# One buffer of high parts becomes a slot of the weight ring, and the split of weights runs two steps ahead instead of three

## The chip, the cores and the metric

The kernel runs on the 8 cores of one Trainium2 chip. Every core runs the same program on its own 64 of the 512 tokens and reads all weights itself. The metric is the device time in microseconds (us) of the slowest core. Each core has five engines with queues of their own, which are in order: TensorE (PE, matmuls), VectorE (DVE), ScalarE (ACT), GpSimd (POOL) and SyncE (SP, which here only issues DMAs). They meet through semaphores. Data moves from HBM to on-chip memory (SBUF) by DMA; matmul results land in accumulator banks (PSUM).

## The reference, cut to what matters

One decoder layer in float32: two token mixers side by side (sparse attention with three branches, and a gated MLP over chunks), cross-attention to 256 memory tokens, and a SwiGLU feed-forward net.

```python
h = rmsnorm(x, norm_mix_g)
q, kv, nsa_g, u, v, merge_g = split(h @ w_in)          # kv: six K/V streams
o_a = nsa_attention(q, compressed, selected, window, sigmoid(nsa_g))
o_b = spatial_gating(gelu(u), gelu(v), ...)
g = sigmoid(merge_g)
x = x + (g[0] * (o_a @ w_proj_a) + g[1] * (o_b @ w_proj_b)) @ w_mix_out
mk, mv = split(rmsnorm(mem, norm_mem_g) @ w_mkv)
x = x + cross_attention(rmsnorm(x, norm_cross_g) @ w_mq, mk, mv) @ w_mo
gt, up = split(rmsnorm(x, norm_ffn_g) @ w_ffn_in)
x = x + (silu(gt) * up) @ w_ffn_out
return rmsnorm(x, norm_final_g)
```

## The kernel before

**Granules.** All weights come as a stream of 254 granules of 1 MB (128 partitions x 2048 float32). `plan()` writes their order out by hand (L51): `kv` granules (the K/V streams, over all 512 tokens) spread among `v`, `q`, `u` and `merge` granules; then `pb`, `pa`; then `mem` granules (keys and values of the memory, 256 tokens wide) spread among `mix` and `mq`; then `mo`, and `gt`, `up`, `out` of the feed-forward net. A granule's place in the list is its step s. In this text kv4 is the fifth `kv` granule, and mem3 the fourth of the eight `mem` ones. Two steps (`memx`) bring memory tokens instead of weights.

**The split.** A float32 weight is used as two parts that TensorE takes at a higher rate. ScalarE copies the granule in a rounded type (`round_granule`, L730: the high part), VectorE subtracts it from the granule in place (`rest_of_granule`, L914: the low part), and TensorE multiplies with both: 8 matmuls for a small granule (L485, L486), 48 for a `kv` or `mem` one (L509 to L511). The low part lies in the granule's own slot of the ring; the high part lies in one of `HI_SLOTS` buffers of 8 KB per partition.

**The queues.** Each engine runs one loop over the steps. At the end of step s ScalarE and VectorE split granule s + `AHEAD`; ahead of that, in the same step, stands all other work that the tables give to that step: scaling a finished `kv` result (`kv_src`, L975 to L978, for kv0 to kv3, at the step after the granule's or later), scaling a `mem` result (`mk` and `mv_t`, L1107 and L1111, at the granule's own step), updating the residual (L1136 to L935, three steps behind a block's last granule), attention's maxima, copies and roots. The result instructions wait for TensorE to end the granule, and what stands behind them on their engine waits with them. The rounding of a granule waits for its landing and until TensorE has used the granule that last had the same high buffer, `HI_SLOTS` granules back (L728).

**The ring.** `place_granules` (L133) gives each granule the slot that was freed longest ago, and SP issues the load when TensorE has used the slot's last owner (L423). There are `SLOTS` slots at first; `MORE` slots come out of the normalised input's space behind the last `kv` granule, one out of the attention output's behind `mix`'s start, and `LAST_MORE` out of the memory tokens' space behind mem7. So around mem6 and mem7 ten slots are in use, and the load of `up0.1`, step 127, takes the slot that mem7 is to free, while `up0.0` takes mem6's; from there on fourteen are in use.

```python
422  elif prev is not None:
423      sp.wait_ge(used, USED[prev])
...
726  act.wait_ge(landed[SLOT[s]], 16 * TURN[s])
728  act.wait_ge(used, USED[SPLIT_STEP[i - HI_SLOTS]])
...
894  round_granule(s + AHEAD)
1160 rest_of_granule(s + AHEAD)
```

Of the kernel before, what the change touches and what calls it, by code (L numbers as in the profile page):

```python
# [116 lines left out]
KV0 = [STEP["kv", n, 0] for n in range(12)]  # L117
KV_LAST = KV0[-1]
MEM_LAST = STEP["mem", 7, 0]
SLOTS, MORE, LAST_MORE = 5, 4, 4  # L120
RING = SLOTS + MORE + 1 + LAST_MORE
FROM_H, FROM_OUTPUT, FROM_MEMORY = KV_LAST + SLOTS, STEP["mix", 0, 0] + SLOTS + MORE, MEM_LAST + SLOTS + MORE + 1
FIRST_USE = list(range(SLOTS)) + [FROM_H + i for i in range(MORE)] + [FROM_OUTPUT] + [FROM_MEMORY + i for i in range(LAST_MORE)]
# [25 lines left out]

place_granules()  # L150
BETWEEN_LAST = max(s for s in range(TO_MEMX) if SLOT[s] == BETWEEN)
AHEAD, HI_SLOTS = 3, 4

TILES = GROUPS * 2

# [45 lines left out]
def build(nc):  # L201
# [19 lines left out]
    with ExitStack() as ctx:  # L221
# [172 lines left out]
        def parts(s):  # L394

            size = 2048 // PARTS[s]
            return [slice(size * i, size * i + size) for i in range(PARTS[s])]
# [6 lines left out]
        with nc.Block() as block:  # L404
# [316 lines left out]
            def _(act):  # L721
                def round_granule(s):
                    if s >= len(GRAN) or s not in SPLIT:
                        return
                    i = SPLIT[s]
                    act.wait_ge(landed[SLOT[s]], 16 * TURN[s])
                    if i >= HI_SLOTS:
                        act.wait_ge(used, USED[SPLIT_STEP[i - HI_SLOTS]])  # L728
                    for part in parts(s):
                        act.activation(hi[i % HI_SLOTS][:, part], raw[SLOT[s]][:, part], ACT.Copy).then_inc(hi_done, 1)  # L730
# [6 lines left out]
                def square_x(i):  # L737

                    act.wait_ge(h_lo_done, 4 * i + 4)
                    act.activation(x_all[:, 4 * i:4 * i + 4], x_all[:, 4 * i:4 * i + 4], ACT.Square).then_inc(x_squared, 1)  # L740
# [13 lines left out]
                    act.dma_start(dst[:], src).then_inc(const_landed, 16)  # L754
                square_x(0)
                square_x(1)
                round_granule(2)
                square_x(2)
                square_x(3)

# [138 lines left out]
            def _(dve):  # L899
# [8 lines left out]
                def rest_of_granule(s):  # L908
                    if s >= len(GRAN) or s not in SPLIT:
                        return  # L910
                    i = SPLIT[s]
                    for n, part in enumerate(parts(s)):
                        dve.wait_ge(hi_done, SPLIT_BEFORE[s] + n + 1)
                        dve.tensor_tensor(lo[SLOT[s]][:, part], raw[SLOT[s]][:, part], hi[i % HI_SLOTS][:, part].bitcast(F32), ALU.subtract).then_inc(lo_done, 1)  # L914
# [26 lines left out]
                def add_squares(i):  # L941

                    dve.wait_ge(x_squared, i + 1)
                    n = chain(dve.tensor_tensor(x_all[:, 0:4], x_all[:, 0:4], x_all[:, 4 * i:4 * i + 4], ALU.add))
                    dve.wait_ge(dve_chain, n)
# [4 lines left out]
                    rest_of_x(k)  # L950
                rest_of_granule(1)
                add_squares(1)
                rest_of_granule(2)
                add_squares(2)
                add_squares(3)
                n = chain(dve.tensor_tensor(x_all[:, 0:2], x_all[:, 0:2], x_all[:, 2:4], ALU.add))
# [340 lines left out]
```

## Time and profile before

| | before |
|---|---|
| time, median of 3 runs (lowest to highest) | 923.83 us (923.31 to 924.41) |
| time of the profiled execution | 934.17 us |
| span of its slowest core (of all cores) | 932.1 us (914.7 to 932.1) |
| TensorE, VectorE, ScalarE busy | 784.6, 694.9, 586.6 us (84%, 75%, 63%) |
| read from HBM | 272.78 MB |
| a load of `w_kv`, `w_merge`, `w_out`: issue to landing, median | 7.7, 10.5, 34.1 us |

The span runs from a core's first to its last instruction. Busy shares are means over stages with different limits; matmuls overlap, so a busy TensorE is not TensorE at its peak. A row that says "idle before, released by" names what ended an engine's wait.

### The profile page before, as it was taken

How to read it: one execution, taken by the hardware profiler on the slowest of the kernel's cores; microseconds unless marked ns; L12 is line 12 of the kernel's file. 1: busy time of each engine (PE TensorE's matmuls, PEld its weight loads, DVE VectorE, ACT ScalarE, POOL GpSimd, SP SyncE). 2: the span in 40 equal slices, each digit the busy share in tenths (PEclk: the TensorE clock that was granted, in tenths of full speed). 3: DMA queues.
4: the chain of work that ended last, by engine and by line, in shares of the span. 5: the costliest groups of instructions: out<-in, count | busy, mean ns of one | idle time of the engine just before them, and what ended most of it. 6: DMA issues, size and time to landing. Idle time of an engine off the chain costs nothing.

```text
span 932.1 us, 9919 instructions; the slowest of 8 cores (914.7 to 932.1 us)
## 1 busy us (share of the span) xinstructions
PE 784.6 (84%) x3884; PEld 622.2 (67%) x3884; DVE 694.9 (75%) x571; ACT 586.6 (63%) x483; POOL 58.3 (6%) x57
## 2 busy tenths in 40 slices
PE   3898999998999999699999898877776867767775
PEld 3677888876776778488897786655555645555554
DVE  4869833367666787998976899877777777877776
ACT  5854434255566765975756697766666666666674
POOL 0123004000000039000000000000000000000000
PEclk9999999999999999899999999999999999999999
DMA  9886686879887987799999899999999999999991
GB/s 273 288 257 213 179 224 169 258 246 281 279 295 226 337 299 231 257 332 337 334 339 339 284 336 340 343 331 335 343 343 336 337 331 344 338 335 337 333 343 75
DMA packets 38782, 273.96 MB, mean 294 GB/s; under 512 B 4432, under 2 KB 4944, under 8 KB 5712
## 3 DMA queue, kind: packets, MB, share of 16 engines
q1 hardware_dynamic: 37440, 271.14, 88.9%
q10 hardware_dynamic: 1296, 2.18, 0.8%
q8 instruction: 32, 0.52, 0.2%
q14 instruction: 14, 0.11, 0.0%
HBM read 272.78 MB, written 0.52 MB: 293 GB/s over the span
## 4 chain that ended last, share of the span: by engine, by line
PE 39%; DMA 38%; DVE 13%; ACT 7%; issue 2%; SPq 0%; ACTq 0%
DMA raw<-w_out 12%; DMA raw<-w_gt 11%; DVE lo L914 9%; DMA raw<-w_up 7%; PE banks L485 7%; DMA raw<-w_kv 6%; PE banks L486 6%; PE banks L509 5%; ACT hi L730 5%; PE banks L511 5%; PE banks L510 5%; PE banks L522 2%; PE banks L671 2%; PE banks L573 1%; DMA raw<-w_u 1%
## 5 line engine op out<-in xcount | busy, mean ns | idle before, releaser
L914 DVE TENSOR_TENSOR lo<-raw,hi 128x2048 fp32r<-128x2048 f32 (+1 forms) x257 | 570.0, 2234 | 185.3 <-ACT hi L730 184.4
L730 ACT ACTIVATE hi<-raw 128x2048 fp32r<-128x2048 f32 (+1 forms) x257 | 472.7, 1852 | 244.7 <-DMA raw<-w_out 46.4
L485 PE MATMUL banks<-hi,st_b 128*128 128x512 f32 x416 | 170.5, 410 | 55.9 <-DVE lo L914 40.4
L486 PE MATMUL banks<-lo,st_b 128*128 128x512 f32 x416 | 164.0, 394 | 0.0
L485 PEld LDWEIGHTS banks<-hi,st_b 128*128 128x128 f32 x416 | 78.5, 189 | 93.7 <-issue 73.1
L485 PE MATMUL banks<-hi,ff_st 128*128 128x512 f32 x176 | 73.2, 416 | 37.3 <-DVE lo L914 17.7
L509 PE MATMUL banks<-h_hi,hi 128*128 128x512 f32 x192 | 76.6, 399 | 24.3 <-DVE h_lo L918 14.2
L485 PE MATMUL banks<-hi,st_a 128*128 128x512 f32 x208 | 85.4, 410 | 9.7 <-DVE lo L914 8.8
L486 PEld LDWEIGHTS banks<-lo,st_b 128*128 128x128 f32 x416 | 78.7, 189 | 14.0
L486 PE MATMUL banks<-lo,st_a 128*128 128x512 f32 x208 | 82.7, 398 | 0.0
L510 PE MATMUL banks<-h_lo,hi 128*128 128x512 f32 x192 | 75.5, 393 | 0.0
L511 PE MATMUL banks<-h_hi,lo 128*128 128x512 f32 x192 | 75.5, 393 | 0.0
L485 PEld LDWEIGHTS banks<-hi,ff_st 128*128 128x128 f32 x176 | 33.4, 190 | 57.9 <-issue 47.6
L486 PE MATMUL banks<-lo,ff_st 128*128 128x512 f32 x176 | 70.0, 398 | 0.0
L522 PEld LDWEIGHTS banks<-const_sb,sb 128*128 128x128 f32 x440 | 56.7, 193 | 13.3 <-ACT sb L791 5.6
L509 PEld LDWEIGHTS banks<-h_hi,hi 128*128 128x128 f32 x192 | 36.7, 191 | 34.7 <-issue 27.0
L522 PE MATMUL banks<-const_sb,sb 128*128 128x64 f32 x440 | 56.9, 272 | 3.4 <-ACT sb L791 2.6
L485 PEld LDWEIGHTS banks<-hi,st_a 128*128 128x128 f32 x208 | 39.8, 191 | 20.8 <-issue 12.1
L486 PEld LDWEIGHTS banks<-lo,st_a 128*128 128x128 f32 x208 | 39.9, 192 | 7.5
L511 PEld LDWEIGHTS banks<-h_hi,lo 128*128 128x128 f32 x192 | 36.5, 190 | 7.8
L510 PEld LDWEIGHTS banks<-h_lo,hi 128*128 128x128 f32 x192 | 36.7, 191 | 7.3
L486 PEld LDWEIGHTS banks<-lo,ff_st 128*128 128x128 f32 x176 | 33.6, 191 | 5.9
(198 smaller groups left out, 838.6 us busy)
## 6 DMA issues: line engine op xcount, KB each, us to landing
raw<-w_gt SPq DMA_DIRECT2D x44, 1024.0 KB, 33.1
raw<-w_up SPq DMA_DIRECT2D x44, 1024.0 KB, 33.2
raw<-w_out SPq DMA_DIRECT2D x44, 1024.0 KB, 34.1
raw<-w_merge SPq DMA_DIRECT2D x32, 1024.0 KB, 10.5
raw<-w_mix SPq DMA_DIRECT2D x16, 1024.0 KB, 13.2
raw<-w_kv SPq DMA_DIRECT2D x12, 1024.0 KB, 7.7
raw<-w_v SPq DMA_DIRECT2D x8, 1024.0 KB, 9.8
raw<-w_q SPq DMA_DIRECT2D x8, 1024.0 KB, 9.3
```

Source lines behind the costliest of these rows:

```text
L485: pe.matmul(acc((name, j)), st, w_hi[:, 512 * i:512 * i + 512], start=k == 0, stop=False)
L486: mm = pe.matmul(acc((name, j)), st, w_lo[:, 512 * i:512 * i + 512], start=False, stop=k == kn - 1)
L509: pe.matmul(dst, a, b_hi[:, k], start=k == 0, stop=False)
L510: pe.matmul(dst, a, b_lo[:, k], start=False, stop=False)
L511: mm = pe.matmul(dst, b, b_hi[:, k], start=False, stop=k == DK - 1)
L522: mm = pe.matmul(summed(b)[:, OWN * i:OWN * i + OWN], sb[j % 2][:, P * i:P * i + P], ii, start=True, stop=True)
L573: mm = pe.matmul(bank[6 + j % 2][:, 128:128 + P], raw[SLOT[s]][:, P * k:P * k + P], blocks[:, k].rearrange("p g n -> p (g n)"), start=k == ...
L671: mm = pe.matmul(bank[7][:, HD * (1 + b):HD * (2 + b)], pt[:, T * b + P * c:T * b + P * c + P], vals[b][:, c, d], start=c == 0, stop=c == 3)
L730: act.activation(hi[i % HI_SLOTS][:, part], raw[SLOT[s]][:, part], ACT.Copy).then_inc(hi_done, 1)
L914: dve.tensor_tensor(lo[SLOT[s]][:, part], raw[SLOT[s]][:, part], hi[i % HI_SLOTS][:, part].bitcast(F32), ALU.subtract).then_inc(lo_done, 1)
```

## The change

The ring has six slots at first instead of five (so eleven around mem7, and fifteen at the end), there are three high buffers instead of four, and ScalarE and VectorE split granule s + 2 in step s instead of s + 3. The memory in use is the same. In the prologue the split of granule 2 is taken out, since step 0 now does it.

```diff
--- before.py
+++ after.py
@@ -117,7 +117,7 @@
 KV0 = [STEP["kv", n, 0] for n in range(12)]
 KV_LAST = KV0[-1]
 MEM_LAST = STEP["mem", 7, 0]
-SLOTS, MORE, LAST_MORE = 5, 4, 4
+SLOTS, MORE, LAST_MORE = 6, 4, 4
 RING = SLOTS + MORE + 1 + LAST_MORE
 FROM_H, FROM_OUTPUT, FROM_MEMORY = KV_LAST + SLOTS, STEP["mix", 0, 0] + SLOTS + MORE, MEM_LAST + SLOTS + MORE + 1
 FIRST_USE = list(range(SLOTS)) + [FROM_H + i for i in range(MORE)] + [FROM_OUTPUT] + [FROM_MEMORY + i for i in range(LAST_MORE)]
@@ -149,7 +149,7 @@
 
 place_granules()
 BETWEEN_LAST = max(s for s in range(TO_MEMX) if SLOT[s] == BETWEEN)
-AHEAD, HI_SLOTS = 3, 4
+AHEAD, HI_SLOTS = 2, 3
 
 TILES = GROUPS * 2
 
@@ -754,7 +754,6 @@
                     act.dma_start(dst[:], src).then_inc(const_landed, 16)
                 square_x(0)
                 square_x(1)
-                round_granule(2)
                 square_x(2)
                 square_x(3)
 
@@ -950,7 +949,6 @@
                     rest_of_x(k)
                 rest_of_granule(1)
                 add_squares(1)
-                rest_of_granule(2)
                 add_squares(2)
                 add_squares(3)
                 n = chain(dve.tensor_tensor(x_all[:, 0:2], x_all[:, 0:2], x_all[:, 2:4], ALU.add))
```

On VectorE between the reads of mem2 and mem3. The kernel before, where the number after `lo` names the slot and `lo_72` is mem3's own low part:

```order
L1107 TENSOR_TENSOR mk<-banks,rstd_bc 128x256
L914 TENSOR_TENSOR lo_63<-raw_49,hi_78 128x2048
L914 TENSOR_TENSOR lo_71<-raw_57,hi_79 128x2048
L1136 TENSOR_TENSOR x_res<-x_res,banks 128x256
L1142 TENSOR_TENSOR x_gain<-x_res,cols_sb 128x256
L933 CAST st_a<-x_gain 128x4x64
L935 TENSOR_TENSOR st_a<-x_gain,st_a 128x4x64
L914 TENSOR_TENSOR lo_72<-raw_58,hi_80 128x2048
L914 TENSOR_TENSOR lo_65<-raw_51,hi_77 128x2048
L914 TENSOR_TENSOR lo_66<-raw_52,hi_78 128x2048
L1107 TENSOR_TENSOR mk<-banks,rstd_bc 128x256
```

The kernel after, where mem3 lies in another slot and its own low part is `lo_69`:

```order
L1105 TENSOR_TENSOR mk<-banks,rstd_bc 128x256
L913 TENSOR_TENSOR lo_66<-raw_51,hi_81 128x2048
L913 TENSOR_TENSOR lo_67<-raw_52,hi_79 128x2048
L1134 TENSOR_TENSOR x_res<-x_res,banks 128x256
L1140 TENSOR_TENSOR x_gain<-x_res,cols_sb 128x256
L932 CAST st_a<-x_gain 128x4x64
L934 TENSOR_TENSOR st_a<-x_gain,st_a 128x4x64
L913 TENSOR_TENSOR lo_68<-raw_53,hi_80 128x2048
L913 TENSOR_TENSOR lo_69<-raw_54,hi_81 128x2048
L913 TENSOR_TENSOR lo_74<-raw_59,hi_79 128x2048
L1105 TENSOR_TENSOR mk<-banks,rstd_bc 128x256
```

Before, mem3's low part is the third one behind the first `mk` row; after, it is the fourth. What stands between it and the second `mk` row goes from two low parts to one.

On VectorE behind the layer norm of v, at the eight reads of kv3. The kernel before, where `lo_64` is kv4's low part and `lo_65` that of the first q granule behind it:

```order
L914 TENSOR_TENSOR lo_64<-raw_50,hi_77 128x2048
L975 TENSOR_TENSOR kv_src_87<-banks,rstd_bc 64x512
L976 TENSOR_TENSOR kv_src_87<-banks,rstd_bc 64x511
L977 TENSOR_TENSOR kv_src_87<-banks,rstd_bc 64x16
L978 TENSOR_TENSOR kv_src_87<-banks,rstd_bc 64x16
L975 TENSOR_TENSOR kv_src_87<-banks,rstd_bc 64x512
L976 TENSOR_TENSOR kv_src_87<-banks,rstd_bc 64x511
L977 TENSOR_TENSOR kv_src_87<-banks,rstd_bc 64x16
L978 TENSOR_TENSOR kv_src_87<-banks,rstd_bc 64x16
L914 TENSOR_TENSOR lo_65<-raw_51,hi_78 128x2048
```

The kernel after, where kv4's low part is `lo_68` and `lo_67` is that of the q granule ahead of it:

```order
L913 TENSOR_TENSOR lo_67<-raw_52,hi_79 128x2048
L973 TENSOR_TENSOR kv_src_88<-banks,rstd_bc 64x512
L974 TENSOR_TENSOR kv_src_88<-banks,rstd_bc 64x511
L975 TENSOR_TENSOR kv_src_88<-banks,rstd_bc 64x16
L976 TENSOR_TENSOR kv_src_88<-banks,rstd_bc 64x16
L973 TENSOR_TENSOR kv_src_88<-banks,rstd_bc 64x512
L974 TENSOR_TENSOR kv_src_88<-banks,rstd_bc 64x511
L975 TENSOR_TENSOR kv_src_88<-banks,rstd_bc 64x16
L976 TENSOR_TENSOR kv_src_88<-banks,rstd_bc 64x16
L913 TENSOR_TENSOR lo_68<-raw_53,hi_80 128x2048
```

kv4's low part has moved from ahead of the eight `kv_src` rows, which wait for kv3 to end, to behind them.

## Rows read from the trace of the kernel before

**Rows 1.** The page: span, and the share of the DMA engines in 40 equal slices.
```profile
span 932.1 us, 9919 instructions; the slowest of 8 cores (914.7 to 932.1 us)
...
DMA  9886686879887987799999899999999999999991
```

**Rows 2.** Busy times by stretch: PE, PEld, DVE, ACT, POOL, granted clock, DMA share, GB/s.
```profile
400.00:425.00 25.00, 25.00 (x166) 22.71 (x164) 23.93 (x22) 18.17 (x14) 0.00 (x0) 1.00 0.99 334
...
450.00:475.00 25.00, 24.98 (x150) 21.71 (x149) 22.92 (x19) 18.02 (x14) 0.00 (x0) 1.00 1.00 339
...
650.00:675.00 25.00, 18.92 (x85) 14.09 (x85) 20.06 (x14) 16.71 (x11) 0.00 (x0) 1.00 1.00 343
```

**Rows 3.** Who waited for whom, whole span: total us, times, longest.
```profile
ACT hi L730 <- DMA raw<-w_out: 46.4, 43, 2.2
```

**Rows 4.** Busy times by stretch around 515 us, and SyncE's issues in order of time.
```profile
512.00:515.00 3.00, 3.00 (x28) 3.00 (x28) 1.05 (x2) 0.38 (x1) 0.00 (x0) 1.00 0.54 227
515.00:518.00 3.00, 1.90 (x13) 1.56 (x12) 2.00 (x2) 2.02 (x3) 0.00 (x0) 1.00 0.71 197
...
507.37 7.85 SPq L424 DMA_DIRECT2D raw<-w_up  x4
```

**Rows 5.** Order of time, VectorE: start us, us, instruction, count, idle before.
```profile
440.57 0.42 DVE L1107 TENSOR_TENSOR mk<-banks,rstd_bc 128x256 f32<-128x256 f32 x1 [1.76 <-PE banks L511]
440.92 4.48 DVE L914 TENSOR_TENSOR lo<-raw,hi 128x2048 fp32r<-128x2048 f32 x2
445.32 0.41 DVE L1136 TENSOR_TENSOR x_res<-x_res,banks 128x256 f32<-128x256 f32 x1
...
446.89 6.69 DVE L914 TENSOR_TENSOR lo<-raw,hi 128x2048 fp32r<-128x2048 f32 x3
455.45 0.42 DVE L1107 TENSOR_TENSOR mk<-banks,rstd_bc 128x256 f32<-128x256 f32 x1 [1.87 <-PE banks L511]
```

**Rows 6.** Who TensorE waited for, 400 to 500 us.
```profile
PE banks L509 <- DVE lo L914: 0.2, 1, 0.2
```

**Rows 7.** Order of time, ScalarE, and busy times by stretch, 372 to 400 us.
```profile
374.01 3.30 ACT L871 ACTIVATE m_hi<-raw,cols_sb 128x256 fp32r<-128x256 f32 x8
...
372.00:390.00 18.00, 11.19 (x49) 8.54 (x49) 16.34 (x21) 17.97 (x25) 0.47 (x1) 0.88 0.71 231
390.00:400.00 10.00, 8.07 (x27) 6.30 (x26) 10.00 (x12) 6.14 (x6) 0.00 (x0) 0.70 1.01 327
```

**Rows 8.** Instructions that touch the weight slots: ns least/median/most, first and last start.
```profile
L730 ACT ACTIVATE hi<-raw x257: 613/1913/1927, 9.0 to 918.5; 128x2048 fp32r<-128x2048 f32 x123, 128x512 fp32r<-128x512 f32 x6
L914 DVE TENSOR_TENSOR lo<-raw,hi x257: 684/2292/3121, 9.7 to 920.4; 128x2048 fp32r<-128x2048 f32 x123, 128x512 fp32r<-128x512 f32 x6
```

**Rows 9.** Order of time, VectorE, 89 to 104 us.
```profile
89.91 1.29 DVE L995 BATCH_NORM_STATS2 bn<-v_tok 128x6 f32<-128x512 f32 x2
...
97.11 2.28 DVE L914 TENSOR_TENSOR lo<-raw,hi 128x2048 fp32r<-128x2048 f32 x1
99.43 0.68 DVE L975 TENSOR_TENSOR kv_src<-banks,rstd_bc 64x512 f32<-64x512 f32 x1
...
103.00 2.29 DVE L914 TENSOR_TENSOR lo<-raw,hi 128x2048 fp32r<-128x2048 f32 x1
```

**Rows 10.** Order of time, TensorE, first two high matmuls of a granule.
```profile
238.47 0.39 PE L485 MATMUL banks<-hi,st_a 128*128 128x512 f32 x1
...
238.92 0.39 PE L485 MATMUL banks<-hi,st_a 128*128 128x512 f32 x1
```

**Rows 11.** Who TensorE waited for, 100 to 290 us: slowest core, then core 2.
```profile
PE banks L509 <- DVE lo L914: 5.4, 4, 2.2
PE banks L485 <- DVE lo L914: 4.0, 2, 2.1
...
PE banks L509 <- DVE lo L914: 3.8, 4, 1.7
PE banks L485 <- DVE lo L914: 1.8, 1, 1.8
```

## The prediction

> **What bounds the kernel now.** I read the span and the DMA line of the page first, then the busy times by stretch, then who waited for whom, and last the order in time on VectorE.
>
> The page gives a span of 932.1 us. On its DMA line the digits 6 and 7 all lie in the first 17 of 40 slices, and a single 8 stands later, in the slice that begins at 513 us [rows 1]. By stretch, the DMA engines are at a share of 0.99 from 400 us and of 1.00 at 450 and at 650 us, and move 334 to 343 GB/s [rows 2]. A granule is 1.05 MB, so it takes 3.1 us at 340 GB/s. VectorE is busy for 22.9 to 23.9 of 25 us up to 475 us, but for 20.1 at 650 us [rows 2]. So there are three regimes. Up to about 290 us, TensorE and the arrival of weights alternate. From there to about 515 us TensorE, VectorE and the DMA are all close to full. After that only the DMA counts: ScalarE's rounding waits for a landing 43 times in the last projection alone [rows 3], so all behind it is as late as the last granule lands. A change can move the end only by moving the time from which the DMA never runs dry again.
>
> That time is visible: between 512 and 518 us the DMA share is 0.54 and 0.71, so that 1.4 and 0.9 us are lost. Of the four `up` loads whose issue begins at 507.37 us [rows 4], the second waits for the end of granule mem7, whose slot it takes. The end of mem7 thus sets when the stream starts for good, and 126 more granules follow.
>
> **The change, part by part.** *The slot.* With eleven slots instead of ten at that point, the load that waits for mem7 is the next one, and one more has landed by then. If mem7 ends at the same time, the end comes one granule earlier: -3.1 us. Bounds: 0 (the stream lacks something else) and -3.8 (both lost pieces, 2.3, and half a granule). SP's queue holds nothing but these loads there, each now waiting for a granule one step earlier; POOL's is untouched.
>
> *The shorter lead, 400 to 515 us.* Here lies the main term. VectorE scales each mem result as it leaves the accumulator (an `mk` row); this instruction waits for TensorE to end that mem granule, and VectorE's queue is in order. Before, the low parts of two granules behind mem are made when VectorE stops there; now that of one. So between the read of mem2 and the end of mem3's own low part there stand four low parts instead of three, as the order on VectorE shows. The cycle in the trace [rows 5]: read at 440.57, two low parts from 440.92, a residual update of four short instructions from 445.32 to 446.89, then mem3's low part, the first of three (6.69 / 3 = 2.23 each), two more, a wait of 1.87 us for TensorE, and the next read at 455.45. In series: 0.35 + 4.40 + 1.57 + 2.23 + 6.33 (mem3 on TensorE, from 449.12 to the read) = 14.88. With one low part more in that series, and one fewer beside mem3, a cycle takes 14.9 + 2.2 = 17.1 us. There are three (to mem2, mem3 and mem4): 3 x 2.2 = 6.6. In the last, a residual update (1.57) also moves ahead of mem4's low part: 8.2 in all. Behind mem5 the same 2.2 is lost again, but the instruction with which cross-attention starts (`mq_t`) also moves forward by one low part; I take that as zero. TensorE waits for low parts for only 0.2 us between 400 and 500 us [rows 6], so its own work fills the cycle now; that does not hide the 2.2, since the longer series runs through both engines in turn. Bounds: 0 (some hand-off in it is parallel after all) and +11.
>
> *The memory rounding, 372 to 400 us.* Eight roundings of memory tokens take 3.30 us on ScalarE [rows 7]; with the shorter lead one more weight granule is rounded behind them instead of ahead. Its high part (1.91 us) and low part (2.29) [rows 8] come later, but VectorE has the same total to do and catches up but for part of one low part: +1.4, between 0 and 2.3. The granted clock was 0.88 of full speed at 372 to 390 us, while TensorE was busy for 11.19 of 18 us, and 0.70 at 390 to 400 [rows 7]. At 1.2 instead of 2.4 GHz a granule's eight matmuls take 3.6 instead of 1.8 us, so two more such granules would add 3.6: the upper end is 5.0 or more. The Trainium skill, page "TensorE: Matmul & The Clock Gate", section "HAM oscillation — how this bites in real kernels", says that waiting for data puts the engine back to the throttled clock, so that the next tile starts cold; by that rule this term is 5.0 and the sum 3.6 larger.
>
> *Up to 118 us.* The reads of the K/V projections stand in VectorE's queue in the same way. kv4's low part ran from 97.11 us, ahead of the eight reads of kv3, which begin at 99.43 and end where the next low part starts at 103.00 [rows 9]. Now it comes behind them. They cannot begin before kv3 ends and take 3.6 us; with a low part of 2.3, kv4 is ready 5.9 us after kv3's end, and two q granules keep TensorE for only 3.6 until then (a pair of matmuls per 0.45 us, four pairs a granule [rows 10]): +2.2. In the same way a statistic of v (1.29 us [rows 9], 1.4 with its end) now stands ahead of kv3's low part, and on ScalarE a gate copy, which waits for TensorE, ahead of a q granule's rounding (about 1, an estimate). Sum +4.6, taken as +5 (0 to 6).
>
> *118 to 290 us.* What the slot can give back here is bounded by TensorE's waits for low parts, 5.4 + 4.0 = 9.4 us from 100 to 290 us on the slowest core, 5.6 on core 2 [rows 11]. With six slots each load starts a granule earlier, and I take all of it as gone. But behind each long kv granule only two instead of three small ones are ready. The third's high part must wait for kv to release its buffer: 1.91 + 2.29 = 4.2 us, where TensorE wants it at 3.6, and each one after it comes 2.25 us behind the last, where TensorE needs 1.8. With five small granules to a group that is 0.6 + 3 x 0.45 = 2.0, for three groups (kv8, kv9, kv10): +6.0. Net -3.4, bounds -9.4 and +6.0. At about 290 us the first score reduction on VectorE stands one low part earlier: about 0.8 back.
>
> *From 520 us on.* From landing to release a granule takes 1.91 + 2.29 and about 2.2 for its matmuls with the hand-offs, 6.4 us; its high buffer is wanted again three landings later, at 9.3. The end of a block adds less than the 2.9 between. Two steps of lead are enough there: 0. If that cover were gone, it would cost nothing until slots came late by as long as a load lies queued. The rounding and the low part taken out of the prologue come back in step 0: 0.
>
> Sum: -3.1 + 8.2 + 1.4 + 5 - 3.4 - 0.8 = +7.3, with a little of the clock 8. It is made on a profiled execution of 934.17 us, 2.1 around its span and 1.1% above the median of 923.83. So 942 for a profiled run, and **932** for the median.
>
> **The rivals.** *The ring wins.* If the shorter lead costs nothing anywhere, TensorE's 9.4 us of waits and the slot's 3.1 come back: 923.8 - 12.5 = 911.3, and halfway, if only the stretch before 290 us behaves so, 918. For it: the gaps in rows 4 and 11 both end in a load that was issued late for want of a slot. Against it: the order on VectorE, where low parts move behind waiting instructions. The Trainium skill, page "Perfetto Trace Analysis", section "Optimization Strategy", says that a gap that repeats on the engine that should be full can mean too few buffers; by that rule this rival is the forecast, and the trace agrees that such gaps are there. Chance 0.17.
>
> *Swallowed.* The new slot lets mem7 end 3.1 us later at no cost. If mem7 ends later by 1.3 to 4.9 us, the time stays within 0.2% (1.8 us): 923.8. For it: the DMA is full from 400 us on. It is decided by whether the mem cycles really get longer. Chance 0.10.
>
> *The early stretch pays in full.* On cores whose weights come early nothing is given back before 290 us: the +6.0 stands without the -9.4, and 7.3 becomes 16.7: 940.5, if the slowest core is one of them. Against it: the slowest core here waits longer for weights than core 2 [rows 11]. Chance 0.07.
>
> **How the numbers follow.** Forecast 0.66, the ring 0.17, swallowed 0.10, early stretch 0.07. A measurement of this kernel tells about 0.2% from no change. Slower by more: 0.66 + 0.07 = 0.73; within: 0.10; faster: 0.17. Half the way to each bound, taken together as a root of squares, is -5.7 and +5.4: the forecast's own range is 926 to 937. The range for 8 in 10 reaches to the ring's halfway case and past the early one: 917 to 942.
>
> **What would show it.** Right: about 17 us from one `mk` read to the next instead of 14.9, and VectorE's waits there longer by 2.2 each; TensorE waiting for low parts for several us between 400 and 500 us; a DMA share below 1.00 before 520 us, because slots come free late; the last projection as before, one landing per 3.1 us; from 100 to 290 us hardly a rounding that waits for a landing, but TensorE still waiting for low parts. Wrong: mem cycles of 14.9 us, or a gap of the DMA at mem7 that is gone altogether.

## The result and the profile after

The changed kernel is slower: four executions took 947.41 to 963.28 us (960.27 in the median) against 923.31 to 924.41 (923.78), and the ratio is 1.027 (95% interval 1.019 to 1.035). Beside a second profile of the kernel before, on another chip, the ratio was 1.017 (1.013 to 1.022). In part of all executions (three of these four) two neighbouring cores show a mean granted clock near 0.95 in place of 0.98 and end some 14 us later, and on one chip nearly all cores of the kernel before do, so ratios are estimated from the faster executions alone, runs of different chips are set against each other only where that is said, and where a "median span" is given it is that over the cores with a mean clock above 0.961: 940.5 us for the changed kernel, 917.4 and 918.5 on two other chips for the one before.

The page of the profiled execution (span 956.0 us on core 2, one of a pair at a low clock), against [rows 1]:

```profile
span 956.0 us, 9920 instructions; the slowest of 8 cores (936.8 to 956.0 us)
...
DMA  8895355587886996699999599999999999999992
```

In its first 23 slices nine digits are below 7, where there were three before, and the last of them, a 5 where an 8 stood, is the slice that ends at 550 us. The stream is less full, and for longer.

From here on I read core 1, which was the slowest before, and core 7, which was the fastest; both are at full clock in nearly all of their time. Stretches are cut at the times at which TensorE ended a granule, read from the events that count them (a granule's number is its step):

| TensorE's granules | forecast | core 1, before to after | core 7, before to after |
|---|---|---|---|
| up to 9 | 0 | 67.0 to 67.0 | 64.3 to 66.6 (+2.3) |
| 9 to 21 | +5 | 68.5 to 75.9 (+7.4) | 68.5 to 75.4 (+7.0) |
| 21 to 60 | -3.4 | 165.0 to 162.1 (-2.9) | 157.6 to 162.0 (+4.5) |
| 60 to 75 | -0.8 | 70.2 to 69.1 (-1.1) | 69.7 to 69.1 (-0.6) |
| 75 to 89 | +1.4 | 42.5 to 43.9 (+1.4) | 41.6 to 43.9 (+2.2) |
| 89 to 117 (mem) | +8.2 | 100.8 to 112.8 (+12.1) | 99.6 to 112.7 (+13.1) |
| 117 to the last | -3.1 | 408.8 to 397.8 (-11.0) | 404.0 to 397.6 (-6.4) |
| sum | +7.3 | +5.8 | +22.1 |

The forecast's sum was worked out on core 1, and there it comes out, but by misses that cancel. It is not what the kernel costs: the five other cores whose clock held up after the change, core 7 among them, show +5.6, +15.2, +17.2, +22.1 and +26.5. The first row is scatter: granule 9 ends at 64.3 to 68.5 us on the cores before, and at 66.3 to 68.9 after.

The cycle of [rows 5] in the changed kernel, VectorE in order of time on core 1:

```profile
448.40 0.42 DVE L1105 TENSOR_TENSOR mk<-banks,rstd_bc 128x256 f32<-128x256 f32 x1 [3.98 <-PE banks L511]
448.74 4.48 DVE L913 TENSOR_TENSOR lo<-raw,hi 128x2048 fp32r<-128x2048 f32 x2
453.14 0.42 DVE L1134 TENSOR_TENSOR x_res<-x_res,banks 128x256 f32<-128x256 f32 x1
...
454.72 6.69 DVE L913 TENSOR_TENSOR lo<-raw,hi 128x2048 fp32r<-128x2048 f32 x3
465.93 0.42 DVE L1105 TENSOR_TENSOR mk<-banks,rstd_bc 128x256 f32<-128x256 f32 x1 [4.52 <-PE banks L511]
```

From read to read it is 17.53 us in place of 14.88. The same five low parts stand between two reads, but mem3's own is now the second of the last group's three, the fourth since the read, and one granule fewer is left for VectorE to do beside mem3. So its wait at the read has grown from 1.87 to 4.52 us.

Who TensorE waited for on core 1, first 100 to 290 us, then 400 to 500 us, against [rows 6, 11]:

```profile
PE banks L509 <- DVE lo L913: 4.6, 5, 2.4
PE banks L485 <- ACT hi L730: 2.2, 3, 0.9
PE banks L485 <- DVE lo L913: 2.1, 5, 1.0
PE banks L485 <- issue: 1.9, 1, 1.9
...
PE banks L485 <- DVE lo L913: 3.8, 4, 1.7
PE banks L509 <- DVE lo L913: 2.8, 3, 1.7
```

In the second stretch 0.2 us of waits for low parts have become 6.6. In the first, 9.4 us have become 10.8 us of waits of all kinds, but the changed kernel is later, and more of its 100 to 290 us lies ahead of granule 21. Cut at the granules, TensorE's waits on core 1 go from 4.7 to 9.5 us between the ends of granules 9 and 21, and from 10.4 to 7.6 between those of 21 and 60; on core 7 the latter go from 5.5 to 7.6. Whom ScalarE waited for from 100 to 290 us on core 1 tells why so much is left, first in the kernel before:

```profile
ACT hi L730 <- PE banks L511: 23.5, 6, 7.5
ACT hi L730 <- DMA raw<-w_kv: 18.6, 6, 6.4
ACT hi L730 <- DMA raw<-w_merge: 17.4, 13, 2.2
ACT hi L730 <- DMA raw<-w_u: 16.1, 6, 8.3
...
ACT hi L730 <- DMA raw<-w_q: 6.4, 2, 4.9
```

and in the changed one:

```profile
ACT hi L730 <- PE banks L511: 67.6, 7, 12.1
ACT q_t L796 <- PE banks L522: 17.6, 2, 13.3
ACT u_t L798 <- PE banks L522: 15.3, 2, 12.0
ACT hi L730 <- PE banks L486: 4.1, 4, 1.5
```

Of 58.5 us of waits for landings 1.5 are left (one wait, in a row not shown), as the sixth slot would have it. In their place roundings wait for TensorE: 71.7 us instead of 23.5. The weights now lie in SBUF, and the high part has no buffer, or stands behind a result that is not there.

Around mem7, by stretch on core 1, against [rows 2, 4]:

```profile
512.00:515.00 3.00, 1.71 (x12) 1.18 (x11) 1.52 (x3) 2.63 (x3) 0.00 (x0) 1.00 1.02 355
515.00:518.00 3.00, 3.00 (x10) 1.54 (x9) 2.51 (x2) 1.14 (x1) 0.00 (x0) 0.59 1.01 339
518.00:524.00 6.00, 6.00 (x48) 5.97 (x47) 2.23 (x7) 3.74 (x9) 0.00 (x0) 0.92 0.27 87
524.00:530.00 6.00, 6.00 (x54) 5.83 (x53) 2.62 (x2) 2.40 (x2) 0.00 (x0) 1.00 0.51 178
530.00:536.00 6.00, 4.90 (x35) 4.37 (x34) 3.63 (x4) 2.96 (x4) 0.00 (x0) 1.00 0.68 257
650.00:675.00 25.00, 19.77 (x88) 14.91 (x89) 20.53 (x12) 16.73 (x12) 0.00 (x0) 1.00 1.01 345
```

The gap of the DMA has moved from 512 to 518 us and grown: of 18 us it is idle for some 9. Everything up to mem7 is late, and the stream waits for it. Behind it the share is 1.00 as before.

### The profile page after: what moved, and what is told of

Its sections match the earlier page's. It is cut to its first block, busy times and chain, and to the rows that moved or that the text cites. A ratio compares the mean times of both kernels' runs of the same rounds, so it can differ in the third digit from the quotient of the medians.

```text
span 956.0 us, 9920 instructions; the slowest of 8 cores (936.8 to 956.0 us)
## 1 busy us (share of the span) xinstructions
PE 807.4 (84%) x3884; PEld 638.8 (67%) x3884; DVE 689.9 (72%) x571; ACT 586.5 (61%) x483; POOL 62.6 (7%) x57
## 4 chain that ended last, share of the span: by engine, by line
PE 42%; DMA 27%; DVE 20%; ACT 8%; issue 3%; SPq 0%; ACTq 0%
DVE lo L913 15%; DMA raw<-w_out 11%; DMA raw<-w_gt 8%; DMA raw<-w_up 7%; PE banks L485 7%; PE banks L509 6%; PE banks L511 6%; PE banks L510 6%; PE banks L486 6%; ACT hi L730 6%; PE banks L522 2%; DMA x_all<-xt 2%; PE banks L573 2%; PE banks L671 2%; PE banks L652 1%
## 5 line engine op out<-in xcount | busy, mean ns | idle before, releaser
L730 ACT ACTIVATE hi<-raw 128x2048 fp32r<-128x2048 f32 (+1 forms) x257 | 472.5, 1851 | 241.3 <-PE banks L511 108.6
L486 PE MATMUL banks<-lo,st_b 128*128 128x512 f32 x416 | 163.2, 392 | 0.0
L485 PE MATMUL banks<-hi,st_a 128*128 128x512 f32 x208 | 89.2, 429 | 14.9 <-DVE lo L913 7.2
L509 PE MATMUL banks<-h_hi,hi 128*128 128x512 f32 x192 | 82.4, 429 | 21.8 <-DVE h_lo L917 13.6
L486 PE MATMUL banks<-lo,st_a 128*128 128x512 f32 x208 | 86.0, 413 | 0.0
L510 PE MATMUL banks<-h_lo,hi 128*128 128x512 f32 x192 | 80.9, 421 | 0.0
L511 PE MATMUL banks<-h_hi,lo 128*128 128x512 f32 x192 | 80.9, 421 | 0.0
L509 PEld LDWEIGHTS banks<-h_hi,hi 128*128 128x128 f32 x192 | 40.2, 209 | 33.2 <-issue 24.7
L511 PEld LDWEIGHTS banks<-h_hi,lo 128*128 128x128 f32 x192 | 40.2, 209 | 8.6
L510 PEld LDWEIGHTS banks<-h_lo,hi 128*128 128x128 f32 x192 | 40.5, 211 | 8.0
L509 PE MATMUL banks<-m_hi,hi 128*128 128x256 f32 x128 | 36.8, 287 | 2.7 <-DVE lo L913 2.7
```

The source lines that it names most:

```text
L485: pe.matmul(acc((name, j)), st, w_hi[:, 512 * i:512 * i + 512], start=k == 0, stop=False)
L486: mm = pe.matmul(acc((name, j)), st, w_lo[:, 512 * i:512 * i + 512], start=False, stop=k == kn - 1)
L509: pe.matmul(dst, a, b_hi[:, k], start=k == 0, stop=False)
L510: pe.matmul(dst, a, b_lo[:, k], start=False, stop=False)
L511: mm = pe.matmul(dst, b, b_hi[:, k], start=False, stop=k == DK - 1)
```

## The experiments

Three theories stood against each other. *Order*: with the shorter lead, low parts fall behind VectorE's waiting reads. *Buffer*: three buffers hold back the third granule's high part. *Either*: each by itself leaves two granules ready behind a long one instead of three, and costs the same.

**The four corners.** e1, the lead alone:

```
-AHEAD, HI_SLOTS = 3, 4
+AHEAD, HI_SLOTS = 2, 4      # and without granule 2's split in the prologue
```

> The shorter lead alone: four high buffers and five ring slots as before, rounding and low parts two steps ahead instead of three. Before took 923.8 us, the changed kernel 947.4 where its cores keep the clock. Theory 'order': the loss comes from low parts that fall behind waiting reads in VectorE's queue, so it is all here: 947 to 951 us, mk reads about 18.7 us apart (112.9 us from granule 89 to granule 117 on TensorE, against 99.7 before). Theory 'buffer': the loss comes from the third step's high part, which has nowhere to go with three buffers; with four nothing is lost here: 922 to 926 us, mk reads 15 us apart. Theory 'either': whichever of the two allows only two ready granules costs all of it, so this run and the next both take 945 to 951.

e2, the buffer alone: `AHEAD, HI_SLOTS = 3, 3`, five slots.

> Three high buffers with the lead of three steps and five ring slots as before. A rounding three steps ahead then waits in ScalarE's queue until TensorE has used the granule of that very step. 'Order': low parts still stand ahead of the reads, so little is lost: 924 to 928 us. 'Buffer': 947 to 951 us, ScalarE waiting for TensorE for some 80 us between 60 and 290 us as in the changed kernel (37.5 before). 'Either': 945 to 951 us.

e3, the change without its slot: `SLOTS = 5`, `AHEAD, HI_SLOTS = 2, 3`.

> The changed kernel with five ring slots as before: three high buffers and the lead of two steps. If the sixth slot gives back a granule's time of 3.1 us at mem7's end, 950.5 us against 947.4 of the changed kernel. If the changed kernel is held by its high buffers all the way to mem7 (weights there lie landed for 10 to 30 us before they are rounded), a slot gives nothing: 947 to 948. [...]

e4, the change without its lead: `SLOTS = 6`, `AHEAD, HI_SLOTS = 3, 3`.

> The changed kernel with the lead of three steps put back: six ring slots, three high buffers. 'Order': the slot's gain without the loss, 917 to 923 us. 'Buffer': as the changed kernel, 945 to 948 us. 'Either': as the changed kernel too; then only the first run tells these two apart.

All ran on one chip, the changed kernel not among them. Ratio to the kernel before, median span, and two stretches on the cores with a mean clock above 0.961 (those of the kernel before are from the first profile, on another chip):

| | ratio (95%) | median span | 9 to 16 | 89 to 117 |
|---|---|---|---|---|
| e1 (lead) | 1.037 (1.032 to 1.042) | 946.5 | 50.9 to 53.2 | 111.2 to 114.4 |
| e2 (buffer) | 1.017 (1.011 to 1.023) | 931.7 | 45.9 to 47.5 | 105.9 to 107.7 |
| e3 (lead, buffer) | 1.037 (1.031 to 1.042) | 944.6 | 51.6 to 52.4 | 111.2 to 114.4 |
| e4 (buffer, slot) | 1.006 (0.997 to 1.015) | 923.0 | 43.1 | 105.9 to 106.1 |
| before | 1 | 917.4 | 44.6 to 46.2 | 99.1 to 100.8 |

The lead alone costs at least what the change cost on its two chips (1.027 and 1.017), with four buffers as with three: e1 and e3 are the same within their intervals. The mem cycles, from read to read, are 17.0, 17.5 and 27.7 us in e1, and 17.0, 17.5 and 27.9 in the changed kernel. So the fourth buffer is worth nothing that shows once the lead is two. It is worth something with the lead of three: e2 loses 14 us, half as much. "Either" is right in that each costs by itself and the two don't add, and wrong in its size, since the lead costs twice the buffer. Part of the ratio of e1 is clock: 26 of its 48 core spans stand at or below 0.961, and 36 of 136 before; the median span leaves these out. VectorE in e4 shows the buffer's own chain, core 0:

```profile
435.16 0.42 DVE L1107 TENSOR_TENSOR mk<-banks,rstd_bc 128x256 f32<-128x256 f32 x1 [1.76 <-PE banks L511]
437.17 4.49 DVE L914 TENSOR_TENSOR lo<-raw,hi 128x2048 fp32r<-128x2048 f32 x2 [1.58 <-ACT hi L730]
...
443.16 6.69 DVE L914 TENSOR_TENSOR lo<-raw,hi 128x2048 fp32r<-128x2048 f32 x3
451.62 0.42 DVE L1107 TENSOR_TENSOR mk<-banks,rstd_bc 128x256 f32<-128x256 f32 x1 [1.76 <-PE banks L511]
```

The read itself is early again, but behind it VectorE waits 1.58 us for a high part: its buffer came free only when TensorE ended mem2. The cycle is 16.46 us, between 14.88 and 17.53. The sixth slot is worth 3 us from granule 9 to 16 with the lead of three (46.0 to 43.1 on cores that kept a clock of 1.00 there) and hardly shows there with the lead of two (51.6 to 52.4 in e3, 50.8 to 51.9 in the changed kernel, on another chip). Over the whole kernel it brings 8.7 us with the lead of three (e2 to e4).

**The order on VectorE alone.** The lead of two stays, and at one kind of step the low part is made ahead of the read:

```
     for n in MEM_READ_AT.get(s, []):     # e5;  e6: KV_READ_AT;  e7: both  (shortened)
+        rest_of_granule(s + AHEAD)       # and not again at the end of the step
         src = turn_bank(n, MEM)
```

> The changed kernel with one exchange on VectorE: at the steps that scale a mem result, the low part of two steps ahead is made before the waiting read instead of behind it. Numbers are the median span over the cores that kept a clock above 0.96, in all executions: 917.4 before, 940.5 changed, 923.0 with the lead of three put back (e4). 'Order': the mem stretch (granule 89 to 117 on TensorE) goes from 112.9 us back to 100 to 103, the end with it: 929 to 932. 'Both': what three buffers cost there stays, 106 us as in e2 and e4, so 933 to 935. 'Buffer': nothing moves, 940.

> The changed kernel with the same exchange at the K/V reads alone. 'Order': granule 9 to 16 takes 45 to 46 us instead of 51 as in e2, and the stretch to granule 60 keeps what the buffers cost: 934 to 936. If the statistics and the gate copies that stand at other places cost those 5 us, not the reads, it stays at 940.

> The changed kernel with both exchanges. If the lead acts through VectorE's order at these reads alone, as with the lead of three put back: 922 to 925. If ScalarE's order (gate copies, gelus and finishing copies ahead of a rounding) has its own part, the sum of the two runs before: 927 to 930.

e8 makes both exchanges in the kernel before.

> The kernel before (lead 3, four buffers, five slots) with both exchanges, so that three granules stand ready behind a read and the read comes one low part later. If the mem cycles and the waits of 8.5 us for low parts from 60 to 290 us hold the end, 908 to 912. If the DMA, full from 402 us on, holds it, 916 to 918. If the later reads keep accumulators busy, above 919.

These ran on the chip on which e14, the changed kernel itself, has 1.017. e5 has 1.0105 (1.009 to 1.012), e6 1.0105 (1.009 to 1.012), e7 1.0063 (1.005 to 1.008). Each exchange gives 0.7% back and both together 1.1 of the 1.7%; by e14's own interval that is between a half and seven tenths. So on this chip half or more of the change's cost is the place of low parts behind waiting reads, as "order" has it. What e7 leaves, 1.0063, is what e4, with the same slots and buffers, has on its chip (1.006); that it is the same cost was not shown. The profiled execution of e7 took 1650.76 us, for a cause that is not known, so no stretch of e7 is read. In e6 granule 9 to 16 takes 43.7 to 44.4 us, at a granted clock of 0.97 to 0.99, instead of 51. In e5 the mem stretch takes 108.6 to 111.7 us, and not the 100 to 103 expected: on core 1 its cycles are 15.9, 17.0 and 27.4 us. There the high part is late, as in e4: behind the reads VectorE waits 1.59 us for it. e8 is no different from the kernel before (0.999, 0.998 to 1.001): with three granules ready the exchange changes nothing. Its mem cycles of 13.9 to 15.8, 15.6 to 16.9 and 25.0 to 25.2 us looked like a cost of the later reads until e13, the kernel before on the same chip, showed 15.0 to 15.5, 15.6 to 16.8 and 23.6 to 24.7; only the last is longer.

**Where along the kernel.** The kernel before, with the lead of two at some steps alone:

```
+SHORT = range(1, 21)        # e9;  e10: range(21, 89);  e11: range(89, 119)
+def lead_to(s):
+    return s + (2 if s in SHORT else AHEAD)
```

> The kernel before with the lead of two steps only at steps 1 to 20, three elsewhere; four buffers, five slots. The lead alone everywhere (e1) cost some 20 us on cores at full clock, 29 in the median over cores. 'Parts add': granule 9 to 21 on TensorE takes 75.5 us instead of 68.5, and this goes through to the end: +7 to +10. 'DMA absorbs': the stream, full from 402 us on, takes up what is lost earlier: +0 to +3.

> The lead of two steps only at steps 21 to 88. 'Parts add': granule 21 to 60 takes 161 us instead of 157.6, granule 75 to 89 takes 43.9 instead of 41.6, together +5.5, and the end +5 to +8. 'DMA absorbs': +0 to +3. If what counts there is the buffer alone (with four nothing is lost): +0 to +1 with stretches as before.

> The lead of two steps only at steps 89 to 118. Granule 89 to 117 takes 111 to 113 us instead of 99.6 in every theory of the order. 'Parts add', with mem7's end setting the stream's start: +11 to +13 at the end. From the traces I rather expect that after mem7 the loads come out sooner (397.5 us from mem7's end to the end, against 404 before, in the lead alone and in the changed kernel): +5 to +7. 'DMA absorbs': +0 to +3.

Median spans, against 918.5 on that chip: 925.0 (+6.5), 923.1 (+4.6), 930.7 (+12.2); ratios 1.009 (1.006 to 1.012), 1.005 (1.002 to 1.007) and 1.013 (1.009 to 1.017). The parts add to 23 us, against 29 of e1 on another chip. The stream, full from 402 us on, swallows next to nothing: in e11 the mem stretch grows from 99.6 to 110.3 us and more, and the end by 12.2. My expectation there, +5 to +7, was wrong: from mem7's end to the last granule e11 takes 397.9 to 402.1 us, but e9 and e10, whose order there is the old one, take 398.3 to 404.6 as well. The 401.7 to 408.9 us of the first profile were no measure of it.

**The other direction.** e12: four ring slots, five buffers, a lead of four.

> The opposite exchange: four ring slots, five high buffers, a lead of four. If the number of granules ready behind a read is what costs or pays everywhere, mem cycles shrink by up to 2.2 us each, 89 to 117 takes 93 to 97 us, but the stream is full from 402 us and mem7's slot comes a granule later: 918 to 922 against 917.4. If TensorE is already the bound with three ready and the missing slot makes weights late: 925 to 932. If the ready granule pays from 60 us on: 908 to 913.

1.050 (1.046 to 1.054). Granule 21 to 60 takes 195 to 206 us, at a clock of 0.87 to 0.92, instead of 157.6 to 165. ScalarE from 100 to 290 us, core 6:

```profile
ACT hi L730 <- DMA raw<-w_u: 42.9, 8, 12.1
ACT hi L730 <- DMA raw<-w_merge: 32.4, 13, 6.3
ACT hi L730 <- DMA raw<-w_kv: 15.9, 6, 8.5
ACT hi L730 <- DMA raw<-w_q: 12.5, 4, 4.4
```

Now 103.7 us of waits for landings, where cores of the kernel before have 42.6 to 64.5. The mem stretch is 98.4 to 99.8 us on the four cores at full clock in it, against 99.1 to 99.6: hardly a gain from a fourth ready granule. So the kernel before stands between two steep sides: with one slot fewer the weights are late (e12 changes the lead and the buffers too; the slot alone was not run), with one step less of lead the split is late.

**Were the late weights an accident?** The forecast's 9.4 us came from one core of one execution.

> The kernel before once more, for a second profile. If the late weights belong to the one execution that was profiled: granule 21 to 60 takes 156 to 160 us on most cores at full clock, few spans above 924 us among cores at full clock, ratio 1.000. If they belong to the kernel: four or five of eight cores at 163 us and more, at full clock.

> The changed kernel on the same chip. If the median span of cores at a clock above 0.96 is the measure, +20 to +24 us against before, ratio 1.02 to 1.03; granule 21 to 60 in 162 us on every core at full clock, 89 to 117 in 111 to 113. If the forecast's +8 was right and the first result an accident of clocks: +6 to +10.

> The kernel before with the low part ahead of the K/V reads only; mem as it was. If the order there costs something even with three granules ready: granule 9 to 16 takes 43 to 44 us instead of 45 and 21 to 60 up to 3 less, ratio 0.995 to 0.998. If it costs nothing while three are ready: 0.999 to 1.001, and the mem cycles back at 14.8, 14.9 and 23.6 us.

e13: 0.999 (0.997 to 1.001), but no core of that chip was at full clock, so its stretches (161.1 to 168.5 us at 0.93 to 0.97) don't answer the question as it was put. TensorE's waits for low parts from 100 to 290 us do: 3.8 to 8.1 us on its eight cores, 4.5 to 9.9 in the first profile. They belong to the kernel; core 1 was at the upper end. e14 fell between its two theories by its ratio, 1.017. By the median span it is in the first: 943.4 against 920.5 us, +23; but on that chip only 35 of 184 core spans of the kernel before are above 0.961, and 43 of 48 of the changed one. e15 has 1.000 (0.998 to 1.002): while three granules are ready, the order at the K/V reads is free.

## Why the prediction was wrong

Forecast were 932 us and 917 to 942; 947 us is what an execution without a pair at the low clock took. The direction held, and so did the mechanism of the mem cycles; the signs that it named are in the trace: mk reads 17.0 and 17.5 us apart, longer waits at them (1.76 and 1.87 to 3.98 and 4.52), TensorE waiting 6.6 us for low parts from 400 to 500 us, one rounding that waits for a landing from 100 to 290 us, the last projection unchanged. The forecast cost of 8 us is about a third of the 23.6 us by which even the fastest execution is slower. On core 7 the sum misses by 14.8 us. The steps that failed:

- **"I take all of it as gone" (118 to 290 us).** The slot was to give back 9.4 us of TensorE's waits, less 6.0 for the missing third granule. On core 1, from which the 9.4 were read, the net came out: -2.9 for -3.4. The landing waits went, but 7.6 us of TensorE's waits are left between granules 21 and 60, 4.0 of them for low parts and 1.7 for high parts. A low part is late there because its high part is late (VectorE waits 20.5 us for high parts), now for want of a buffer and not of a weight, or because it stands behind a read of a K/V result (53.5 us of waits in `keys` and `v_turn`, 9.5 before); how the 7.6 divide was not found out. What failed is to take core 1's 9.4 for the kernel's. Core 7 had 5.5 us to give, has the same 7.6 left, and its stretch got longer by 4.5, which is 7.9 of the 14.8. With the lead of two alone (e10, on another chip) the two fastest cores take 160.8 us there, against 157.6 and 157.7 before. This is the rival "the early stretch pays in full" (940.5), which I gave 0.07 because I went by the slowest core of one execution. In the changed kernel all cores at full clock take 162.0 to 163.2 us there, the early and the late.
- **"I take that as zero" (behind mem5).** That cost 2.2, as the sentence before it had reckoned. From mem5's end to mq's last granule it is 8.7 us before and 11.0 after on six of the eight cores; on the other two, core 7 among them, the clock step told below adds 1.6. The start of cross-attention, which was to make up for it, waits for TensorE instead. VectorE on core 1 before:

```profile
486.58 0.42 DVE L1111 TENSOR_TENSOR mv_t<-banks,rstd_bc 128x256 f32<-128x256 f32 x1 [4.92 <-PE banks L511]
...
497.37 0.42 DVE L1146 TENSOR_SCALAR mq_t<-banks 128x256 f32<-128x256 f32 x1
```

and after:

```profile
501.36 0.42 DVE L1109 TENSOR_TENSOR mv_t<-banks,rstd_bc 128x256 f32<-128x256 f32 x1 [4.92 <-PE banks L511]
...
514.23 0.42 DVE L1144 TENSOR_SCALAR mq_t<-banks 128x256 f32<-128x256 f32 x1 [1.27 <-PE banks L522]
```

  `mq_t` stands one low part earlier in the queue and comes 2.1 us later behind mem5's read (12.87 against 10.79).
- **The other mem cycles** were sized well: 2.2, 2.2 and 3.8 forecast, 2.2, 2.65 and 4.3 measured (14.78 to 16.98, 14.88 to 17.53, 23.57 to 27.89). The mem stretch of core 7 has a further 1.6 us. After a wait of 2.06 us for a high part, TensorE did one granule at the lower of its two clock levels, 1.2 GHz: matmuls start every 0.43 us there, and every 0.23 before and after. The row of that stretch:

```profile
503.00:509.00 6.00, 4.24 (x16) 3.56 (x16) 6.00 (x3) 3.02 (x3) 0.00 (x0) 0.72 0.84 317
```

  Five of the eight cores, core 1 among them, had the same step between mem5 and mem6 in the kernel before (from 498 to 502 us core 1 had a granted clock of 0.57), so there it costs nothing new. The rule of the Trainium skill that the prediction weighed (page "TensorE: Matmul & The Clock Gate", section "HAM oscillation — how this bites in real kernels") has the next tile start cold after a wait for data. The trace agrees in this place, and not everywhere: on core 7 of the changed kernel the granted clock was 1.00 from 100 to 290 us, through waits of up to 2.4 us. At the memory rounding, where the rule was weighed, the term was 1.4 and 2.2 us, not 5.0; the clock from granule 75 to 89 went from 0.88 to 0.92 on core 1 and from 0.96 to 0.92 on core 7.
- **Up to granule 21**, +5 was taken with an end at +6; it cost 7.0 to 7.4. e6, in which the exchange at the K/V reads takes 7 us off granule 9 to 16, shows that these reads alone carry as much.
- **The slot**, -3.1, came out in the mean only. From mem7's end to the landing of granule 128 the six cores whose clock held up take 7.6 to 10.6 us before and 4.8 to 7.1 after, 3.5 less in the mean; cores 1 and 7 gained 5.7 and 5.2, beyond the bound of 3.8. On core 1 a further 5.3 us came from the stream itself (392.4 against 387.1 us for the last 125 landings), which belongs to that execution and hid the misses above. That core 1's sum came out was luck.
- **From profile to median.** I took 10 us off a profiled execution that was slow on core 1 for reasons of its own. The timed runs leave no trace, so how the slowest core's 23.6 us (947.4 less 923.8) divide is not known beyond core 7's +22.1.

The rival "the ring wins" drew on the Trainium skill, page "Perfetto Trace Analysis", section "Optimization Strategy", by which a repeating gap can mean too few buffers. The trace has it both ways: e12, with a slot less, has 103.7 us of landing waits and is 5% slower, and the changed kernel has 1.5 and is slower too, since what was given for the slot, the third step of lead above all, leaves the split late.

## What to carry to other kernels

A lead in an in-order queue is counted by what is ready when the queue stops at a wait: list, for each instruction that waits for the slow engine, what stands ahead of it and what behind, and price each item that moves behind it by its full duration once per such wait, also where something else seems to make up for it. A buffer moved from one stage to its neighbour takes away a wait that one can see and makes one that one can't; before counting a wait as gone, follow the same instruction to the next resource that it needs. Work the sum out on a fast core and on a slow one: a term that differs between them is a term of that execution.

## What the runs showed of the hardware

- The weights of the two cores of a pair don't come equally early: in the first profile granule 21 to 60 took 157.7 and 164.6 us on cores 2 and 3, 164.8 and 157.6 on cores 6 and 7, and from 100 to 290 us roundings waited 43.0 and 46.1, 48.1 and 42.6 us for landings there. Cores 0 and 1 were both late (163.3 and 165.0 us; 64.5 and 58.5). The changed kernel evens this out (162.0 to 163.2 on all cores at full clock), at the price of the early ones.
- On one chip TensorE was granted 0.91 to 0.93 in the mem stretch of the kernel before, where others granted 0.98 to 1.00, and the stretch took 103.2 to 104.8 us instead of 99.1 to 100.8. The changed kernel, which waits more, was granted 0.95 to 1.00 in the same stretch there. That fits the smaller ratio on that chip, 1.017 against 1.027; it was not tried by itself.
